# Units 1 to 8 of a hybrid decoder layer make their gates as 64 by 64 products in quarters of the array

### Which function is being tuned?

```python
def rg_lru_mixer(x_in, conv_w, conv_b, w_a, b_a, w_i, b_i, lam):
    u = causal_depthwise_conv(x_in, conv_w) + conv_b
    uh = u.reshape(bsz, s, N_LRU_HEADS, LRU_HEAD_DIM)
    r = jax.nn.sigmoid(jnp.einsum('bshd,hde->bshe', uh, w_a).reshape(bsz, s, d) + b_a)
    i = jax.nn.sigmoid(jnp.einsum('bshd,hde->bshe', uh, w_i).reshape(bsz, s, d) + b_i)
    log_a = RG_LRU_C * r * jax.nn.log_sigmoid(lam)
    a = jnp.exp(log_a)
    drive = jnp.sqrt(-jnp.expm1(2.0 * log_a)) * (i * u)
    _, h = lax.associative_scan(_lru_combine, (a, drive), axis=1)
    return h

def reference(...):
    xn = rms_norm(h, ln_g)
    proj = jnp.einsum('bsd,de->bse', xn, w_in)
    b_gate, c_gate, x_conv, g_conv, x_lru, g_lru = jnp.split(proj, splits, axis=-1)
    y_conv = headwise_rms_norm(short_conv_mixer(b_gate, c_gate, x_conv, conv_w), 8, conv_out_g) * silu(g_conv)
    y_lru = headwise_rms_norm(rg_lru_mixer(x_lru, ...), 16, lru_out_g) * silu(g_lru)
    h = h + jnp.einsum('bse,ed->bsd', jnp.concatenate([y_conv, y_lru], axis=-1), w_out)
    return rms_norm(h, final_g)
```

### What does the change do?

Units 1 to 8 now take the path that units 9 to 31 took: eight 64 by 64 products instead of four of 128 by 128, and three casts instead of one. The order of the work on all engines stays. The count that half 1 waits for is adjusted, since the exchanged casts now begin in unit 1.

```diff
     def by_block(u):
 
-        return u >= 9
+        return u >= 1
...
         if by_block(u):
             if i == 1:
                 h.wait_ge(v_gw, 4)
-                h.wait_ge(v_UX, 2 * (u - 8))
+                h.wait_ge(v_UX, 2 * u)
             last = None
             for two in range(2):
                 chans, rows = slice(two * 64, (two + 1) * 64), slice((two ^ i) * 64, (two ^ i) * 64 + 64)
```

### What does the profiler show before the change?

One profiled execution on the slowest core, in us unless ns is written; L12 is line 12 of the kernel. 1 busy time (PEld: TensorE's weight loads), 2 busy tenths in 40 slices (PEclk: granted clock), 3 DMA queues, 4 the chain that ended last, 5 costly groups with the idle time before them and its releaser, 6 DMA issues.

```text
span 967.8 us, 16372 instructions; the slowest of 8 cores (966.1 to 967.8 us)
## 1 busy us (share of the span) xinstructions
PE 946.6 (98%) x4560; PEld 426.2 (44%) x4560; DVE 770.3 (80%) x820; ACT 762.7 (79%) x1053; POOL 148.6 (15%) x279
## 2 busy tenths in 40 slices
PE   5999999999999999999999999999999999999997
PEld 3444444444444444444444444444444444444443
DVE  4689999997888887888888887888787777777644
ACT  6699999997987877887878887877877878877522
POOL 2122222221111111111111111111100000100000
PEclk9999999999999999999999999999999999999999
DMA  8998877787545566445566545555334554330442
GB/s 215 162 143 153 132 131 134 130 150 142 106 108 116 101 139 137 107 105 113 108 142 133 108 105 111 111 120 108 72 73 87 109 109 91 77 74 23 131 153 109
DMA packets 47464, 113.16 MB, mean 117 GB/s; under 512 B 28177, under 2 KB 28305, under 8 KB 43538
## 3 DMA queue, kind: packets, MB, share of 16 engines
q0 software_dynamic: 7344, 54.79, 35.4%
q1 hardware_dynamic: 39602, 56.96, 20.3%
q10 hardware_dynamic: 432, 0.37, 0.1%
HBM read 143.83 MB, written 16.78 MB: 166 GB/s over the span
## 4 chain that ended last, share of the span: by engine, by line
PE 93%; DMA 4%; ACT 1%; issue 1%; SPq 1%; DVE 0%; ACTq 0%; DVEq 0%; POOLq 0%
PE ps L426 66%; PE ps L515 22%; DMA xin<-x 2%; DMA Y<-x 1%; PE ps L484 1%; PE ps L479 1%; PE ps L470 1%; PE ps L473 1%; DMA wbuf<-w_in_r 1%; SPq L235 0%; ACT L699 0%; ACT l L699 0%; ACT l L701 0%; ACT l L709 0%; ACT cY L715 0%
## 5 line engine op out<-in xcount | busy, mean ns | idle before, releaser
L426 PE MATMUL ps<-xnT,wbuf 128*128 128x512 bf16 x3056 | 677.1, 379 | 1.5 <-ACT l L656 1.0
L426 PEld LDWEIGHTS ps<-xnT,wbuf 128*128 128x128 bf16 x3056 | 296.7, 98 | 365.7 <-issue 12.2
L515 PE MATMUL ps<-wout,Y 128*128 128x512 bf16 x1024 | 229.0, 379 | 0.0
L515 PEld LDWEIGHTS ps<-wout,Y 128*128 128x128 bf16 x1024 | 100.0, 98 | 121.0 <-issue 0.6
L881 DVE SCALAR_TENSOR_TENSOR l<-l,PAR,l 128x1024 f32<-128x1024 f32 x96 | 123.0, 1281 | 10.7 <-ACT l L656 4.2
L1013 DVE TENSOR_TENSOR xr<-ps,xr 128x512 f32<-128x512 f32 x56 | 38.5, 690 | 86.5 <-PE ps L515 86.5
L737 ACT ACTIVATE l<-ps,epsb 128x512 f32<-128x512 f32 x64 | 42.2, 697 | 72.1 <-PE ps L484 72.1
L325 POOL TENSOR_TENSOR sto<-sto,mhalf 128x1 f32<-128x1 f32 x31 | 30.5, 985 | 376.2 <-DVE sto L985 376.2
L916 DVE SCALAR_TENSOR_TENSOR cB<-cA,PAR,cB 128x1024 f32<-128x1024 f32 x64 | 82.1, 1283 | 6.7 <-POOL cA L347 3.0
L967 DVE TENSOR_TENSOR_SCAN l<-l,HS 128x1024 f32<-128x1024 f32 x32 | 75.2, 2351 | 7.2 <-DVE l L959 7.2
L727 ACT ACTIVATE cA<-ps,epsb 128x512 f32<-128x512 f32 x64 | 40.6, 689 | 30.9 <-PE ps L479 30.9
(11 more groups left out here) (93 smaller groups left out, 1043.6 us busy)
## 6 DMA issues: line engine op xcount, KB each, us to landing
wbuf<-w_in_r POOLq DMA_DIRECT2D x30, 1536.0 KB, 14.5
xin<-x SPq DMA_DIRECT2D x28, 512.0 KB, 4.9
xr<-x SPq DMA_DIRECT2D x28, 512.0 KB, 14.1
out<-xr SPq DMA_DIRECT2D x27, 512.0 KB, 2.7
Y<-x SPq DMA_DIRECT2D x8, 512.0 KB, 12.1
wout<-w_out_r POOLq DMA_DIRECT2D x8, 512.0 KB, 15.9
wbuf<-w_in_r POOLq DMA_DIRECT2D x12, 256.0 KB, 11.2
out<-xin SPq DMA_DIRECT2D x4, 512.0 KB, 2.7
```

The lines of the kernel that those rows point to most:

```text
L426: last = h.matmul(b, lhsT=wbuf[s][:, kk, k, :], rhs=xnT[m % 2][:, k, half(i)], start=(k == 0), stop=(k == NK - 1))
L515: last = h.matmul(bank[b], lhsT=y_block(m, t, c), rhs=wout[:, c, half(i)], start=(c == 0), stop=(c == 15))
```

### How long did it take before?

| what | value |
|---|---|
| median of 3 runs | 970.31 us |
| the profiled execution's own time | 968.85 us |
| its span, slowest core | 967.8 us |
| TensorE matmul (PE) busy | 946.6 us, 98% |
| VectorE (DVE) busy | 770.3 us, 80% |
| ScalarE (ACT) busy | 762.7 us, 79% |
| share of PE in the chain that ended last | 93% |

### Did it help?

New time over old: 1.005, so close to no change.

The changed kernel takes 974.13 us (median of 6 runs) against 969.99 us (6 runs). The ratio is 1.005 with a 95% interval of 1.0039 to 1.0061, which is 3.8 to 5.9 us slower. The profiled execution takes 973.26 us, its slowest core spans 972.2 us.

The account below looks back on a forecast made before the run. The prediction took TensorE, which never rests in units 1 to 8, as the bound, with VectorE and ScalarE nearly as full. It summed 970.3 + 1.5 us of TensorE loss, plus a little for waits, to 972 us, range 969 to 975.5.

Parts of the forecast that it names:

- The step that failed: VectorE, units 1 to 8: cast's extra 0.65 us set against its 0.53 us wait for ScalarE, leaving 0.12 us a unit.
- TensorE's term: TensorE's gates, units 1 to 8: the fourth, alone, costs 0.40 for 0.22; about 0.2 us a unit lost, 1.5 over eight.
- the two run side by side and don't add: Units 1 to 8: VectorE's leftover 0.12 us a unit runs beside TensorE's larger loss and is not added.
- its upper end: Range's slow end, 975.5 us: VectorE's whole 0.65 us a unit in units 1 to 8 lands on TensorE as well.
- the sum: Whole kernel: 970.3 plus TensorE's 1.5 us, with a little for waits, gives 972 us.
- VectorE's 0.65 us: VectorE's cast, units 1 to 8: grows from 0.69 to 1.34 us, first start to last end, 0.65 more.

### Why the prediction had the direction right and the size too small

**The main cause is VectorE's casts, not TensorE's products.** In units 1 to 8 the change turns one cast of `lUH` into three, the last two with the channel groups exchanged. From the first cast's start to the next product's start VectorE takes 1.35 us instead of 0.60. These 0.75 us lie in a ring that closes once per unit and in which no engine waits for TensorE: casts, the product that ends the recurrent mixer's output, ScalarE's second tanh, its exponentials and logarithm, the drive product, the scan, the next unit's taps and casts. Before, VectorE's drive products came every 22.30 us in units 3 to 5 (117.77, 140.07, 162.37), a little faster than TensorE's 22.45. After, everything runs at 23.01, and from the first gate of unit 1 to the first of unit 9 it is 189.7 us instead of 184.9. With three casts but whole-array gates a unit took 22.88 us and the kernel 974.06 us, three quarters of the loss (3.7 of 4.8 us); the exchange of the channel groups, which that kernel did without, makes the casts 0.12 us a unit longer. With quarters but one cast a unit took 22.68 us.

**The step that failed** is the one that set VectorE's longer casts against a wait of VectorE's: "0.65 more, against 0.53 us that it now waits for ScalarE ahead of the drive product", which left 0.12 us a unit, to be hidden beside TensorE's own loss. It took a wait for slack. VectorE waits there because ScalarE's result comes late; but ScalarE's tanh needs a buffer that VectorE frees behind the casts. Make the casts longer, and ScalarE starts later: it now waits 0.63 us for VectorE, where it waited for nothing, and VectorE's wait at the drive product is still 0.49. Work behind the product that frees the buffer did find slack there: in two of the units VectorE paused for 0.46 us on the way from there to the drive product, the wait was gone, and the unit still took 23.01 us. What really was to spare for the casts was the 0.15 us between the ring's 22.30 and TensorE's 22.45. So 0.71 us more in the ring cost 0.56 us a unit, where the prediction had 0.2. The casts' cost was also read as 0.65 us, by durations; it is 0.75 from start to start, because the product behind the one cast started 0.09 us ahead of its end, and behind the exchanged casts it starts 0.03 after theirs.

**TensorE's term was right.** It was forecast at 0.2 us a unit, since the fourth gate product stands alone and takes a round of quarters and a second change to quarters and back for itself. With VectorE's work left as before, a unit took 22.68 us against 22.45: 0.23. The first three gates cost what they cost before (0.55 us and 0.10 for going to quarters, against 0.65), the lone fourth 0.43 instead of 0.22. With the fourth put beside the others and one cast, a unit fell to about 22.26 us and the kernel took 967.83 us, 0.1% less than the kernel before (ratio 0.9976 to 0.9997).

**That the two run side by side and don't add was right as well**, only the larger of them was taken for the smaller. TensorE's 22.68 us lies hidden under the ring's 23.01; alone, quarters cost 2.1 us over the eight units and three casts 3.7, together 4.8. When the kernel was changed so that VectorE freed that buffer earlier, with all the casts kept, ScalarE's wait was gone, but only 1.5 of the 4.8 us came back: every second unit took 22.68 us, the others 22.93, and VectorE's own queue was then about as long as TensorE's unit.

**Unit 1 pays more**: 23.49 us against 22.48 to unit 2's first gate. The casts keep their 23.01 us, but TensorE comes closer behind them in unit 1: its first gate starts 0.82 us behind the first cast's start there, and 1.30 behind it from unit 2 on. The second gate's row names the cause, an idle time of 0.24 us that the exchanged cast ended.

**That the time fell into the range** is owed to its upper end and not to the sum, which gave 972. That end, 975.5 us, is eight times VectorE's 0.65 us on 970.3. It names the casts as the cost, but not the ring through which they cost, and that 0.65 us is near the 0.56 that a unit lost is luck. Taken "as well", as the prediction words it, on top of TensorE's 1.5 us it would have been 977.0.

The Trainium skill's page "TensorEngine Tiling (Array Packing)", section Key Properties, says that changing the tiling mode drains the engine and that tiles work independently. The trace agrees where TensorE is not held up: with quarters and one cast, the step into quarters costs about 0.10 us and the step out as much (0.31 us from a round's start to the next projection, against 0.22 between whole products), while the first two gate products, which use different quarters, start within 0.01 us of each other in units 2 to 8. In unit 1 of that kernel the second started 0.34 us behind the first with no wait listed, so that the first three gates took three rounds and not two; the runs don't show why.

### What carries over to other kernels?

A wait is slack only if the awaited engine doesn't in turn wait for what you lengthen: follow the awaited instruction back one unit, buffers that come free included, before subtracting a wait from a cost. Where several engines run close to the pace (here 22.30 us a unit against 22.45), compare the length of each ring per unit, not busy shares, and take the maximum. A form of work that pays in one stage must be priced again in another: here, in units 9 and up, the same casts fall into a stage where VectorE waits for TensorE's output products (77.9 us in all between 250 and 880 us, before the change), and the gates stand together. No run here tested what the quarters are worth there.

### What did the runs show of the hardware that was not expected?

In these kernels a VectorE cast that starts in other partitions than the one before it, in its input or its output, does not overlap with it. In the changed kernel the first exchanged cast, which reads from partition 0 and writes from 64, starts 0.03 us after the end of the one before it, 0.45 us after its start; the same cast in place started 0.34 us after it, before its end. From the first cast to the product behind the casts that makes 1.35 us against 1.23, 0.12 us a unit. The Trainium skill's page "VectorE: DVE Perf Modes", section "Two Vector instructions with no wait between them", says that an instruction whose input or output starts in another quadrant of partitions than the last one is held until all earlier ones have finished. The trace agrees; in the in-place form, the product behind the casts, which goes back to partition 0, starts 0.03 us after their end as well.

A cast of 64 partitions takes as long as one of 128 with the same columns, 0.42 us each: splitting by channels halved nothing.

Two quarter products that use different quarters don't always run side by side. In the changed kernel with the fourth gate put beside the third, where the second gate had started 0.30 us late behind its cast, the fourth started 0.44 us behind the third with no wait listed; with one cast and the same order the two started within 0.06 us of each other from unit 2 on.
